# Three gate units of a hybrid encoder layer: part of their DVE side work moved behind the second tile's bank read

## The chip, the cores and the metric

The program runs on all 8 cores of one Trainium2 chip, one batch element per core, with no traffic between cores. The metric is the device time of the slowest core in microseconds (us). TensorE is PE, VectorE is DVE, ScalarE is ACT, GpSimd is POOL; SP only issues DMAs. Each engine executes its own instructions in the order of the program and waits on semaphores for the others.

## The reference, cut to what matters

One encoder layer. Three branches (convolution, windowed attention, memory attention) are each projected to 1024 channels and weighted by a sigmoid gate of the layer's input x; the weighted sum goes through w_o, a normalisation, a gated feed-forward layer and a second normalisation. The change lies in the gates:

```python
gates = jax.nn.sigmoid(gate_logits + b_gate).reshape(B, S, N_BRANCHES, D)
merged = gates[:, :, 0] * y_conv + gates[:, :, 1] * y_attn + gates[:, :, 2] * y_mem
x = layer_norm(DEEPNORM_ALPHA * x + merged @ w_o, ln1_g, ln1_b)
```

Here gate_logits is a slice of x @ w_in, 3 x 1024 columns wide, for 2048 tokens and 1024 input channels.

## The kernel before, in words

The 1024 output channels are handled as four pairs of 128 (dp = 0 to 3). Pair 0 is computed with plain products, mixed into the attention and convolution work (`c_main`, with `c_gate` and `c_out`). Pairs 1 to 3 are computed by `c_unit`, one call for each pair, half of the tokens (Q = 0 or 1, two blocks of 512 tokens) and branch (b = 0, 1, 2). Pairs 1 and 2 run their calls in the order Q outer, b inner, from the loop at L1124 to L1134.

A call of `c_unit` (a *unit*) makes four gate tiles of 128 channels x 512 tokens. The tiles are a 2x2 block matrix product (channel halves by token halves), done with seven half products in place of eight. This needs sums of the operands. The weight sums come from `fold` (L811, three DVE instructions at L813, L814 and L815, bf16, both operands in SBUF): one fold for each unit. The token sums come from `token_sums` (four DVE instructions at L826, 128x2048 bf16, both operands in SBUF; the second and third need the first, the fourth needs the second): one set for each Q, used by all units of this Q. I call them S1 to S4 in the order in which they are made.

A unit puts 11 groups of four matmuls on PE (L238, 128x512 each, 44 in all): seven half products and four branch projections (`branch`). In order, with the bank that each writes: product 1 into x, product 2 into y, projection 11, product 3 onto x, product 4 into z, projection 22, product 5 onto x, projections 21 and 12, product 6 onto x, product 7 onto z. Products 3, 5 and 6 add onto a bank that ACT has just copied, so each of them waits for the ACT copy (L927) of what stood in x before. Product 7 waits for DVE's read of bank z.

On DVE a unit has, in order: the sum of copy and bank y (`plus`, L930, tile 11), the gating of the last tile of the unit before (`gated`, L938), the gating of tile 11, then whatever the list `work` holds, then the read of bank z for the second tile (`plus`, tile 22; this is the read that product 7 waits for), the gating of tile 22, the second read of bank z (`plus`, tile 12, releases z), and the gating of tile 21. Tile 12's tanh and gating stand in the next unit (`c_pend`). On ACT a unit has: copy (L927), tanh of the last tile of the unit before (L934), tanh of tile 11, copy, copy, tanh of tile 22, tanh of tile 21. From the second branch on, each gating is followed by an addition on POOL (L947).

The list `work` carries DVE work for later units. I call the first four units of pair 1 A (Q = 0, b = 0), B (b = 1), C (b = 2) and D (Q = 1, b = 0). In A the list holds B's fold and then S4 of Q = 0 (A's own product 7 needs it); in B it holds C's fold and then S1 and S2 of Q = 1; in C it holds S3 and S4 of Q = 1. D is the first unit that uses the sums of Q = 1.

PSUM has eight banks, handed out in a ring. A unit takes seven.

Of the kernel before, what the change touches and what calls it, by code (L numbers as in the profile page):

```python
# [98 lines left out]
def build_nc():  # L99
    plan = _build(None)[1]  # L100
    return _build(plan)[0]

def _build(plan):
# [133 lines left out]
    def mm(out, lhsT, rhs, start, stop, deps=(), inc=False, onto=False):  # L237
        return pe.run(lambda: nc.tensor.matmul(out, lhsT, rhs, start=start, stop=stop, skip_group_check=onto), deps, inc)  # L238
# [558 lines left out]
    def load_wg(dp, deps):  # L797
        r = dp % 2
        for b in range(3):
            t_wg[dp, b] = load(wgs[r][:, b], w_g_d[:, dp, b], deps)  # L800
            if b == 0:
                t_wo_[dp] = load(wos[r], w_out_d[:, dp])

    def cache_w1(n):
        j0 = w1c["j"]
        w1c["j"] = min(22, j0 + n)
        t = load(w1b_d[j0:w1c["j"]], w_f1_d[j0:w1c["j"]], [pe.tok()])
        for j in range(j0, w1c["j"]):
            w1_raw[j] = t
# [7 lines left out]
    def halves(P, A):  # L817
        return [A[:, P, i, 4 * j:4 * j + 4, :] for i in range(2) for j in range(2)]
# [69 lines left out]
    sg_tok, sg_steps = [None, None], [None, None]  # L888
# [9 lines left out]
    def fold_wg(dp, b, deps):  # L898
        t_ws[dp, b] = fold(wgs[dp % 2][:, b], WS[dp, b], [t_wg[dp, b], deps])

    def c_unit(dp, Q, b, work):
        raw, sums, wo = wgs[dp % 2][:, b], WS[dp, b], wos[dp % 2]
        A11, A12, S3, A22 = halves(Q, xh)
        S1, S2, S4 = (SG[Q][:, i] for i in range(3))
        sa = sg_tok[Q]

        def product(bk, form, rhs, first, deps):
            for kc in range(4):
                w = raw[:, form, kc, :] if form < 4 else sums[:, form - 4, kc, :]
                tk = mm(ps[:, bk, :], w, rhs[:, kc, :], first and kc == 0, kc == 3,  # L910
                        deps if kc == 0 else (), inc=(kc == 3), onto=not first)
            return tk

        def branch(i, j):
            tt = 2 * Q + i
            src = (U0, qT, qmT)[b]
            dep = ([t_sT[tt, c] for c in range(4)], [t_oT[n] for n in range(4 * tt, 4 * tt + 4)],
                   [t_omT[u] for u in range(4 * tt, 4 * tt + 4)])[b]
            bk, dd = banks.alloc(1)
            for kc in range(4):  # L920
                tk = mm(ps[:, bk, :], wo[:, b, kc, j * 128:(j + 1) * 128], src[:, kc, 512 * tt:512 * tt + 512], kc == 0, kc == 3,
                        [dd, t_wo_[dp], dep] if kc == 0 else (), inc=(kc == 3))
            return bk, tk

        def copy(bk, tk):
            buf, free = tiles.pop(0)
            return buf, act.run(lambda: nc.scalar.copy(buf, ps[:, bk, :]), [tk, free])  # L927

        def plus(buf, bk, deps):
            return dve.run(lambda: nc.vector.tensor_tensor(out=buf, in0=buf, in1=ps[:, bk, :], op=ALU.add), deps)  # L930

        def tanh(buf, src, j, deps):
            dc = b * 8 + 2 * dp + j
            return act.run(lambda: nc.scalar.activation(buf, src, AF.Tanh, bias=bgate[:, dc:dc + 1], scale=0.5), [deps, t_bg])  # L934

        def gated(i, j, buf, t_th, o):
            bk, tk = o
            t_y = dve.run(lambda: nc.vector.scalar_tensor_tensor(  # L938
                out=buf, in0=buf, scalar=1.0, in1=ps[:, bk, :], op0=ALU.add, op1=ALU.mult), [tk, t_th])
            banks.release(bk, t_y)  # L940
            tt = 2 * Q + i
            if b == 0:
                c_state[i, j] = (buf, t_y)
                return
            acc, t_acc = c_state[i, j]
            out = acc if b == 1 else merged[dp][:, j, tt * 512:(tt + 1) * 512]
            t = pool.run(lambda: nc.gpsimd.tensor_tensor(out=out, in0=acc, in1=buf, op=ALU.add), [t_acc, t_y])  # L947
            tiles.append((buf, [t]))
            if b == 1:
                c_state[i, j] = (acc, t)  # L950
            else:
                t_mg[dp, tt, j] = t
                tiles.append((acc, [t]))

        x, dx = banks.alloc(1)
        k11, t1 = copy(x, product(x, 0, A11, True, [dx, t_wg[dp, b], t_xt[2 * Q:2 * Q + 2]]))
        last = [f() for f in c_pend[:1]]
        y, dy = banks.alloc(1)
        t_c = plus(k11, y, [product(y, 3, A12, True, [dy]), t1])
        banks.release(y, t_c)  # L960
        for f in c_pend[1:]:
            f(*last)
        del c_pend[:]
        th11 = tanh(k11, k11, 0, [t_c])
        o11 = branch(0, 0)
        k12, t_u = copy(x, product(x, 6, S2, False, [t1, t_ws[dp, b], sa[2]]))
        z, dz = banks.alloc(1)
        t5 = product(z, 4, S1, True, [dz, sa[1]])
        o22 = branch(1, 1)
        gated(0, 0, k11, th11, o11)  # L970
        for f in work:
            f()
        k22, t3 = copy(x, product(x, 5, S3, False, [t_u, sa[3]]))
        t_c22 = plus(k22, z, [t5, t3])
        th22 = tanh(k22, k22, 1, [t_c22])
        gated(1, 1, k22, th22, o22)
        o21 = branch(1, 0)
        o12 = branch(0, 1)
        k21, free = tiles.pop(0)
        th21 = tanh(k21, ps[:, x, :], 0, [product(x, 1, A22, False, [t3]), free])  # L980
        banks.release(x, th21)
        t_p = product(z, 2, S4, False, [t_c22, sa[4]])
        t_c12 = plus(k12, z, [t_p, t_u])
        banks.release(z, t_c12)
        gated(1, 0, k21, th21, o21)
        c_pend.append(lambda: tanh(k12, k12, 1, [t_c12]))
        c_pend.append(lambda th: gated(0, 1, k12, th, o12))
        return t_p
# [134 lines left out]
    for dp in (1, 2):  # L1123
        for Q in range(2):  # L1124
            for b in range(3):
                u_done = pe.tok()
                work = []
                if Q == 0 and b < 2:
                    work.append(lambda: fold_wg(dp, b + 1, [u_done, s_done]))
                if Q == 1 and b == 2:  # L1130
                    work.append(lambda: fold_wg(dp + 1, 0, [u_done]))
                if dp == 1 and Q == 0:
                    work += (sg_steps[0][3:], sg_steps[1][0:2], sg_steps[1][2:])[b]
                c_unit(dp, Q, b, work)  # L1134
        if dp == 1:
            load_wg(3, [pe.tok()])
            cache_w1(3)
# [34 lines left out]
    for b in range(3):  # L1172
        u_done = pe.tok()
        c_unit(3, 0, b, [lambda: fold_wg(3, b + 1, [u_done])] if b < 2 else [])
# [4 lines left out]
    for b in range(3):  # L1179
        c_unit(3, 1, b, [lambda: fold_w1(b)] if b < 2 else [])  # L1180
# [667 lines left out]
```

How the kernel before makes its waits and increments, by code:

```python
    def wait(self, deps):  # L45
        last = {}
        for tok in _flat(deps):
            k = id(tok[1] if tok[0] == "E" else tok[0])
            if k not in last or last[k][-1] < tok[-1]:
                last[k] = tok
        for tok in last.values():
            if tok[0] == "E":
                _, src, v = tok
                k = id(src)
                if self.seen.get(k, 0) >= v:
                    continue
                self.seen[k] = v
                src.needed.add(v)
                if self.plan is not None:
                    self.eng.wait_ge(src.sem, src.vmap[v])
            else:
                sem, val = tok
                k = id(sem)
                if self.seen.get(k, 0) >= val:
                    continue
                self.eng.wait_ge(sem, val)
                self.seen[k] = val
# [1 line left out]
    def run(self, fn, deps=(), inc=True):  # L69
        self.wait(deps)
        ins = fn()
        if inc:
            self.v += 1
            if self.plan is None or self.v in self.plan[self.name]:
                ins.then_inc(self.sem, 1)
                self.real += 1
                self.vmap[self.v] = self.real
            return ("E", self, self.v)
        return None
# [70 lines left out]
    def dma(e, out, in_, slot, deps=()):  # L150
        e.wait(deps)
        e.eng.dma_start(out=out, in_=in_).then_inc(slot.sem, 16)
        slot.count += 16
        return slot.tok()
```

## Time and profile before

| | |
|---|---|
| median of 3 runs | 972.08 us (971.94 to 972.39) |
| the profiled execution: its own time | 972.42 us |
| its span, slowest core (core 3) | 971.4 us (all cores 966.9 to 971.4) |
| PE busy | 937.4 us, 97% of the span |
| DVE busy | 631.5 us, 65% |
| ACT busy | 437.5 us, 45% |
| POOL busy | 260.2 us, 27% |
| chain that ended last | PE 88%, DMA 4%, ACT 3%, DVE 2%, issue 2% |

The span is the time from the first to the last instruction of the core; the execution's own time has 1.0 us around it. A row of the timeline names start and length in us, the engine, the line, what is written and read, how many instructions are merged in the row, and in brackets the idle time before it with what ended it. PE at 97% means that little is to be had except where PE stands still.

### The profile page before, as it was taken

The page shows a single profiled execution, that of the slowest core. Times are in us where ns is not written, and L with a number is a line of the kernel's source. Part 1 is how long each engine was busy: PE and PEld are TensorE (multiplying, and loading weights), DVE is VectorE, ACT ScalarE, POOL GpSimd, SP SyncE. Part 2 cuts the span into 40 slices and gives each one's busy share as a digit, 9 for nine tenths or more (in the row PEclk, how much of TensorE's full clock was granted, in tenths as well). Part 3 has the DMA queues.
Part 4 walks back from the last instruction along what each step waited for, and adds up shares of the span by engine and source line. Part 5 has one row for each costly group of instructions (what it writes and reads, how often), then busy time and mean ns, then how long its engine had stood idle before and what let it go on. Part 6 is the DMA issues. An engine that isn't in the chain of part 4 may idle for free.

```text
span 971.4 us, 16466 instructions; the slowest of 8 cores (966.9 to 971.4 us)
## 1 busy us (share of the span) xinstructions
PE 937.4 (97%) x5501; PEld 437.3 (45%) x5501; DVE 631.5 (65%) x1049; ACT 437.5 (45%) x720; POOL 260.2 (27%) x281
## 2 busy tenths in 40 slices
PE   3999999999999999999999999999999999999996
PEld 1454544553445444444445444444444444444442
DVE  1313476665777757565669798886565666664887
ACT  1125657575663444444457456655110444443111
POOL 3200000111135335343333245543200133333002
PEclk9999999998999999999999999999999999999999
DMA  9998134482439999710668176675533323220312
GB/s 132 163 176 160 24 76 102 64 151 51 66 65 127 119 142 129 103 65 2 131 205 337 31 158 170 165 175 129 173 130 112 111 90 114 85 93 7 131 65 87
DMA packets 39683, 112.12 MB, mean 115 GB/s; under 512 B 4976, under 2 KB 16888, under 8 KB 38608
## 3 DMA queue, kind: packets, MB, share of 16 engines
q0 software_dynamic: 11104, 41.16, 29.2%
q1 hardware_dynamic: 28496, 69.91, 22.7%
q8 instruction: 45, 0.74, 0.3%
q14 instruction: 38, 0.31, 0.1%
HBM read 132.49 MB, written 30.47 MB: 168 GB/s over the span
## 4 chain that ended last, share of the span: by engine, by line
PE 88%; DMA 4%; ACT 3%; DVE 2%; issue 2%; POOL 0%; DVEq 0%; ACTq 0%; POOLq 0%; SPq 0%
PE ps L238 87%; DMA arena<-w_q 2%; DMA arena<-xt 1%; ACT arena L604 1%; DMA gexp_scratch<-arena 1%; PE ps L1283 1%; ACT arena L652 1%; DVE arena L597 0%; ACT arena L607 0%; PE ps L767 0%; PE ps L695 0%; POOL arena L152 0%; ACT arena L731 0%; ACT arena L1521 0%; DVE arena L826 0%
## 5 line engine op out<-in xcount | busy, mean ns | idle before, releaser
L238 PE MATMUL ps<-arena 128*128 128x512 bf16 (+5 forms) x5091 | 921.2, 359 | 23.3 <-DMA arena<-xt 14.6
L238 PEld LDWEIGHTS ps<-arena 128*128 128x128 bf16 (+2 forms) x5091 | 417.2, 98 | 510.1 <-issue 66.8
L1332 ACT COPY arena<-ps 128x512 f32<-128x512 f32 x132 | 76.5, 587 | 132.0 <-PE ps L238 132.0
L1342 POOL TENSOR_TENSOR arena<-arena 128x512 bf16<-128x512 f32 x66 | 89.6, 1358 | 142.0 <-DVE arena L1335 141.9
L1335 DVE TENSOR_TENSOR arena<-arena,ps 128x512 f32<-128x512 f32 x132 | 88.0, 684 | 39.8 <-PE ps L238 39.6
L947 POOL TENSOR_TENSOR arena<-arena 128x512 f32<-128x512 f32 (+1 forms) x48 | 63.8, 1337 | 104.3 <-DVE arena L938 104.1
L1198 ACT ACTIVATE arena<-arena 128x1024 bf16<-128x1024 f32 x26 | 27.5, 1058 | 93.6 <-DVE arena L1647 87.5
L938 DVE SCALAR_TENSOR_TENSOR arena<-arena,ps 128x512 f32<-128x512 f32 x72 | 49.2, 683 | 23.9 <-ACT arena L934 17.1
L1212 POOL TENSOR_TENSOR rs<-mvt,eps_t 128x1 f32<-128x1 f32 x32 | 25.9, 809 | 132.6 <-DVE mvt L1208 90.6
L930 DVE TENSOR_TENSOR arena<-arena,ps 128x512 f32<-128x512 f32 x54 | 37.0, 686 | 35.3 <-ACT arena L927 19.7
L927 ACT COPY arena<-ps 128x512 f32<-128x512 f32 x54 | 31.6, 586 | 55.9 <-PE ps L238 55.9
L152 POOL DMA_DIRECT2D arena<-w_g x21 | 11.3, 546 | 168.5 <-PE ps L238 167.3
L652 ACT ACTIVATE arena<-ps 128x1024 bf16<-128x1024 f32 x46 | 46.6, 1025 | 14.6 <-PE ps L238 14.3
L934 ACT ACTIVATE arena<-arena,bgate_sb 128x512 f32<-128x512 f32 x54 | 39.0, 723 | 31.2 <-DVE arena L930 31.2
L655 DVE TENSOR_TENSOR arena<-arena 128x1024 bf16<-128x1024 bf16 x46 | 33.3, 725 | 29.4 <-ACT arena L652 29.3
L814 DVE TENSOR_TENSOR arena<-arena 128x512 bf16<-128x512 bf16 x53 | 46.4, 875 | 6.6 <-DVE arena L813 1.4
L1220 DVE SCALAR_TENSOR_TENSOR arena<-arena,rs 128x1024 f32<-128x1024 f32 (+1 forms) x32 | 45.7, 1432 | 1.2
L1216 DVE SCALAR_TENSOR_TENSOR arena<-arena,mvt 128x1024 f32<-128x1024 f32 (+1 forms) x33 | 41.9, 1273 | 0.9 <-DVE mvt L1208 0.2
L1338 ACT ACTIVATE arena<-arena 128x512 f32<-128x512 f32 x66 | 41.9, 635 | 0.4 <-DVE arena L1335 0.4
L813 DVE TENSOR_TENSOR arena<-arena 128x1024 bf16<-128x1024 bf16 x53 | 37.7, 711 | 0.2 <-DMA arena<-w_bf_cache 0.2
L359 ACT CAST arena<-ps 128x512 bf16<-128x512 f32 (+1 forms) x32 | 18.3, 572 | 39.8 <-PE ps L238 39.8
L1241 DVE SCALAR_TENSOR_TENSOR arena<-arena,ps 128x1024 f32<-128x1024 f32 x16 | 19.4, 1217 | 14.8 <-PE ps L238 14.7
(120 smaller groups left out, 577.9 us busy)
## 6 DMA issues: line engine op xcount, KB each, us to landing
arena<-w_bf_cache SPq DMA_DIRECT2D x44, 512.0 KB, 4.2
arena<-u_scratch SPq DMA_DIRECT2D x64, 135.0 KB, 3.7
arena<-x SPq DMA_DIRECT2D x16, 512.0 KB, 13.3
y_scratch<-arena SPq DMA_DIRECT2D x16, 512.0 KB, 7.0
arena<-y_scratch SPq DMA_DIRECT2D x16, 512.0 KB, 5.1
out<-arena SPq DMA_DIRECT2D x15, 512.0 KB, 2.6
arena<-w_f POOLq DMA_DIRECT2D x22, 256.0 KB, 4.8
arena<-w_g POOLq DMA_DIRECT2D x9, 512.0 KB, 19.3
```

The source lines that it names most:

```text
L238: return pe.run(lambda: nc.tensor.matmul(out, lhsT, rhs, start=start, stop=stop, skip_group_check=onto), deps, inc)
L652: t_p = act.run(lambda: nc.scalar.activation(flat, bank2(b), AF.Exp, scale=0.125), [tk, PTw_free[rp], btab["t"]])
L814: t2 = dve.run(lambda: nc.vector.tensor_tensor(out=S[:, 2, :], in0=B[:, 2, :], in1=S[:, 0, :], op=ALU.subtract), [t1])
L934: return act.run(lambda: nc.scalar.activation(buf, src, AF.Tanh, bias=bgate[:, dc:dc + 1], scale=0.5), [deps, t_bg])
L938: t_y = dve.run(lambda: nc.vector.scalar_tensor_tensor(out=buf, in0=buf, scalar=1.0, in1=ps[:, bk, :], op0=ALU.add, op1=ALU.mult), [tk, t_th])
L947: t = pool.run(lambda: nc.gpsimd.tensor_tensor(out=out, in0=acc, in1=buf, op=ALU.add), [t_acc, t_y])
L1216: return dve.run(lambda: nc.vector.scalar_tensor_tensor(out=buf, in0=buf, scalar=mvt[:, k % 4, 0:1], in1=tab, op0=ALU.subtract, op1=ALU.mu ...
L1220: return dve.run(lambda: nc.vector.scalar_tensor_tensor(out=dst, in0=buf, scalar=rs, in1=tab, op0=ALU.mult, op1=ALU.add), deps)
L1332: return act.run(lambda: nc.scalar.copy(buf, ps[:, b, :]), deps)
L1335: return dve.run(lambda: nc.vector.tensor_tensor(out=buf, in0=buf, in1=ps[:, b, :], op=ALU.add), deps)
L1338: return act.run(lambda: nc.scalar.activation(buf, src, AF.Silu), deps)
L1342: return pool.run(lambda: nc.gpsimd.tensor_tensor(out=dst, in0=up, in1=gate, op=ALU.mult), deps)
```

## The change

`c_unit` gets a second list, `late`, that it runs after the gating of tile 22, so behind DVE's first read of bank z. The loop uses it for the three units A, B and C only. In A the own S4 stays in front and B's fold moves behind. In B the fold of C stays in front and S1, S2 of Q = 1 move behind. In C, S3 and S4 of Q = 1 move behind. No instruction is added or taken away. Only DVE's order changes.

```diff
-    def c_unit(dp, Q, b, work):
+    def c_unit(dp, Q, b, work, late=()):
...
         t_c22 = plus(k22, z, [t5, t3])
         th22 = tanh(k22, k22, 1, [t_c22])
         gated(1, 1, k22, th22, o22)
+        for f in late:
+            f()
         o21 = branch(1, 0)
         o12 = branch(0, 1)
...
                 if dp == 1 and Q == 0:
-                    work += (sg_steps[0][3:], sg_steps[1][0:2], sg_steps[1][2:])[b]
-                c_unit(dp, Q, b, work)
+                    sums = (sg_steps[0][3:], sg_steps[1][0:2], sg_steps[1][2:])[b]
+                    c_unit(dp, Q, b, work if b else sums, sums if b else work)
+                else:
+                    c_unit(dp, Q, b, work)
```

DVE in units B and C before, from B's first row to D's first. L930 are the reads of banks (`plus`: tile 11, 22, 12 of each unit), L938 the gatings, L813 to L815 a fold, L826 the token sums:

```order
L930 TENSOR_TENSOR arena<-arena,ps 128x512
L938 SCALAR_TENSOR_TENSOR arena<-arena,ps 128x512 x2
L813 TENSOR_TENSOR arena<-arena 128x1024
L814 TENSOR_TENSOR arena<-arena 128x512
L815 TENSOR_TENSOR arena<-arena 128x512
L826 TENSOR_TENSOR arena<-arena 128x2048 x2
L930 TENSOR_TENSOR arena<-arena,ps 128x512
L938 SCALAR_TENSOR_TENSOR arena<-arena,ps 128x512
L930 TENSOR_TENSOR arena<-arena,ps 128x512
L938 SCALAR_TENSOR_TENSOR arena<-arena,ps 128x512
L930 TENSOR_TENSOR arena<-arena,ps 128x512
L938 SCALAR_TENSOR_TENSOR arena<-arena,ps 128x512 x2
```

The last two rows already belong to C. In C the next row before is `L826 ... x2` (S3 and S4) and then the reads. The same stretch of B now:

```order
L930 TENSOR_TENSOR arena<-arena,ps 128x512
L938 SCALAR_TENSOR_TENSOR arena<-arena,ps 128x512 x2
L813 TENSOR_TENSOR arena<-arena 128x1024
L814 TENSOR_TENSOR arena<-arena 128x512
L815 TENSOR_TENSOR arena<-arena 128x512
L930 TENSOR_TENSOR arena<-arena,ps 128x512
L938 SCALAR_TENSOR_TENSOR arena<-arena,ps 128x512
L826 TENSOR_TENSOR arena<-arena 128x2048 x2
L930 TENSOR_TENSOR arena<-arena,ps 128x512
L938 SCALAR_TENSOR_TENSOR arena<-arena,ps 128x512
L930 TENSOR_TENSOR arena<-arena,ps 128x512
L938 SCALAR_TENSOR_TENSOR arena<-arena,ps 128x512 x2
```

The pair at L826 has gone past the read of tile 22 and its gating; it now stands ahead of the read of tile 12, the gating of tile 21, and C's first read. In C now, behind C's own first rows:

```order
L930 TENSOR_TENSOR arena<-arena,ps 128x512
L938 SCALAR_TENSOR_TENSOR arena<-arena,ps 128x512
L826 TENSOR_TENSOR arena<-arena 128x2048 x2
L930 TENSOR_TENSOR arena<-arena,ps 128x512
L938 SCALAR_TENSOR_TENSOR arena<-arena,ps 128x512
L930 TENSOR_TENSOR arena<-arena,ps 128x512
```

Here S3 and S4 have moved in the same way; the last row is D's first read. PE, ACT and POOL keep their order.

## Rows read from the trace of the kernel before

**Rows 1.** What PE waited for, whole span: total us, times, longest us.

```profile
PE ps L238 <- DVE arena L930: 1.3, 1, 1.3
```

**Rows 2.** Timeline of PE, 300 to 500 us.

```profile
304.71 28.65 PE L238 MATMUL ps<-arena 128*128 128x512 bf16 x132
334.67 153.13 PE L238 MATMUL ps<-arena 128*128 128x512 bf16 x708 [1.31 <-DVE arena L930]
```

**Rows 3.** Timeline of DVE, unit A and B's first read.

```profile
317.14 0.69 DVE L930 TENSOR_TENSOR arena<-arena,ps 128x512 f32<-128x512 f32 x1 [1.04 <-PE ps L238]
...
319.62 0.68 DVE L813 TENSOR_TENSOR arena<-arena 128x1024 bf16<-128x1024 bf16 x1
...
321.28 1.22 DVE L826 TENSOR_TENSOR arena<-arena 128x2048 bf16<-128x2048 bf16 x1
322.42 0.68 DVE L930 TENSOR_TENSOR arena<-arena,ps 128x512 f32<-128x512 f32 x1
324.02 0.69 DVE L938 SCALAR_TENSOR_TENSOR arena<-arena,ps 128x512 f32<-128x512 f32 x1 [0.92 <-ACT arena L934]
324.84 0.69 DVE L930 TENSOR_TENSOR arena<-arena,ps 128x512 f32<-128x512 f32 x1
325.44 0.68 DVE L938 SCALAR_TENSOR_TENSOR arena<-arena,ps 128x512 f32<-128x512 f32 x1
326.63 0.69 DVE L930 TENSOR_TENSOR arena<-arena,ps 128x512 f32<-128x512 f32 x1 [0.51 <-PE ps L238]
```

**Rows 4.** Timeline of DVE, units B and C and D's first read.

```profile
328.85 0.68 DVE L813 TENSOR_TENSOR arena<-arena 128x1024 bf16<-128x1024 bf16 x1
...
331.38 2.55 DVE L826 TENSOR_TENSOR arena<-arena 128x2048 bf16<-128x2048 bf16 x2
333.84 0.68 DVE L930 TENSOR_TENSOR arena<-arena,ps 128x512 f32<-128x512 f32 x1
335.44 0.69 DVE L938 SCALAR_TENSOR_TENSOR arena<-arena,ps 128x512 f32<-128x512 f32 x1 [0.92 <-ACT arena L934]
...
337.60 0.69 DVE L930 TENSOR_TENSOR arena<-arena,ps 128x512 f32<-128x512 f32 x1 [0.27 <-PE ps L238]
...
339.81 3.78 DVE L826 TENSOR_TENSOR arena<-arena 128x2048 bf16<-128x2048 bf16 x2
343.51 0.67 DVE L930 TENSOR_TENSOR arena<-arena,ps 128x512 f32<-128x512 f32 x1
...
347.25 0.69 DVE L930 TENSOR_TENSOR arena<-arena,ps 128x512 f32<-128x512 f32 x1 [0.27 <-PE ps L238]
```

**Rows 5.** Timeline of POOL, units B and C.

```profile
329.08 1.57 POOL L947 TENSOR_TENSOR arena<-arena 128x512 f32<-128x512 f32 x1 [8.44 <-DVE arena L938]
336.27 2.50 POOL L947 TENSOR_TENSOR arena<-arena 128x512 f32<-128x512 f32 x2 [5.62 <-DVE arena L938]
339.02 3.48 POOL L947 TENSOR_TENSOR arena<-arena 128x512 f32<-128x512 f32 x2 [0.25 <-DVE arena L938]
```

**Rows 6.** Timeline of ACT, units A to C.

```profile
321.37 0.59 ACT L927 COPY arena<-ps 128x512 f32<-128x512 f32 x1 [1.98 <-PE ps L238]
...
330.86 0.59 ACT L927 COPY arena<-ps 128x512 f32<-128x512 f32 x1 [1.95 <-PE ps L238]
334.62 0.72 ACT L934 ACTIVATE arena<-arena,bgate_sb 128x512 f32<-128x512 f32 x1 [3.17 <-DVE arena L930]
335.25 0.67 ACT L934 ACTIVATE arena<-ps,bgate_sb 128x512 f32<-128x512 f32 x1
...
338.38 0.72 ACT L934 ACTIVATE arena<-arena,bgate_sb 128x512 f32<-128x512 f32 x1 [0.52 <-DVE arena L930]
339.29 0.59 ACT L927 COPY arena<-ps 128x512 f32<-128x512 f32 x1 [0.19 <-PE ps L238]
341.88 0.59 ACT L927 COPY arena<-ps 128x512 f32<-128x512 f32 x1 [2.00 <-PE ps L238]
```

## The prediction, made before the changed kernel ran

> **What bounds the kernel now.** PE is busy 97% of the span, so I went first to the list of what PE waited for. There the reader is to find a wait that belongs to the changed units: one of 1.3 us for a DVE read at L930 [rows 1]. Next I read PE's timeline around it. It shows unbroken matmuls, one gap of 1.31 us that ends at 334.67, and then 153 us without a gap [rows 2]. So no DMA stands behind these units that could swallow a gain or hide a loss: what PE gains or loses here reaches the end of the program.
>
> Then DVE's timeline, with each unit's first read (L930, tile 11) as the ruler. PE brings it about, so from one unit to the next it tells PE's pace. A to B: 326.63 - 317.14 = 9.49 us [rows 3]. I take 9.49 as the undisturbed unit, since no PE wait lies in it; over 44 matmuls that is 0.2157 us each, 0.86 for a product of four. B to C: 337.60 - 326.63 = 10.97, so 1.48 lost (the gap of 1.31 and what it costs to get going). C to D: 347.25 - 337.60 = 9.65, 0.16 lost [rows 3, 4]. In both units the read of tile 22 came late behind `work`: at 333.84 and 343.51, each right behind the token sums [rows 4]. So at most 1.48 + 0.16 = 1.64 us is to be had.
>
> **The change part by part.** Nothing is added or removed, so each part is a question of what is late next. Between DVE's `late` and the next unit's first read stand the read of tile 12 and the gating of tile 21. Two instructions of this kind that follow at once start 0.60 apart (324.84, 325.44) [rows 3], so the next unit's first read comes 1.20 after `late` ends.
>
> *Who waits for the next unit's first read.* Tanh 11 on ACT needs it, 0.78 after the read's start (337.60 to 338.38). Behind that tanh, in ACT's order, stands the copy of bank x, at the earliest 0.63 later (334.62 to 335.25, two tanh in a row); it takes 0.59 [rows 6]. Product 5 on PE waits for that copy, since it adds onto the bank. I take 0.15 from the copy's end to PE, as from the DVE read that ended at 334.52 to PE at 334.67 [rows 2, 4]. Sum: 2.15 after the read's start. When does PE get to product 5? In C: product 7 of B started at 334.67 and lasts 0.86, so C started at 335.53, and product 5 comes after 24 matmuls, 5.18 later, at 340.71; that is 3.11 after the first read at 337.60. So a first read may be 3.11 - 2.15 = 0.96 late for free, and each us beyond is a PE wait at product 5. This is what the move has to be weighed against.
>
> *Unit A.* S4 stays in front and starts where the fold started, 319.62. DVE is free 1.14 later (321.28 to 322.42). Now the copy bounds the read of tile 22: 321.37 + 0.59 + 0.10 (ACT to DVE) = 322.06 [rows 3, 6]. The gating of 22 follows 1.60 later (322.42 to 324.02), at 323.66, and DVE is free at 324.26. The fold takes 1.66 (319.62 to 321.28) with POOL quiet, so tile 12 is read at 325.92 instead of 324.84, and B's first read is at 327.12, 0.49 late. Below 0.96: free. B's product 3 needs the fold. B starts at 326.63 - 2.07 = 324.56 (the distance that C had, 335.53 to 337.60), product 3 stands behind twelve matmuls, at 327.15, and the fold is over about 1.1 us before.
>
> *Unit B.* The gating of 11 and C's fold come 0.49 later. The fold took 2.53 here (328.85 to 331.38), 0.87 more than in A, and POOL's addition at 329.08 lies inside it and is itself stretched from 1.25 (half of 2.50) to 1.57 [rows 4, 5]. I keep 2.53: 329.34 + 2.53 = 331.87 for the read of tile 22, against 333.84 before (the copy allows 330.86 + 0.59 + 0.10 = 331.55). PE would reach product 7 at 334.67 - 1.31 = 333.36, and the read is over by 332.70. The wait of 1.48 is gone. This is the intended gain. Gating of 22 at 333.47, DVE free at 334.07.
>
> Now S1 and S2. How long is the pair there? Alone it occupies DVE 2.46 (331.38 to 333.84). In C it took 3.70 (339.81 to 343.51), with two POOL additions in the same time that needed 3.48 instead of 2.50 [rows 4, 5]. These are the two bounds. At the new place the gating of 22 has just been issued, and POOL's addition follows a gating by 0.83 (335.44 to 336.27): it comes at 334.30, 0.23 after S1 started. So exactly one addition waits behind S1 and comes in ahead of S2. One meeting cost the fold 0.87, so I take 2.46 + 0.87 = 3.33. The old place in B had no meeting, since POOL had finished at 330.65 and the next gating was behind the sums.
>
> The Trainium skill (SBUF — State Buffer, Who interferes with whom) says that a DVE instruction with two SBUF inputs contends with a GpSimd instruction that reads SBUF, that whoever issues first keeps the shared pair for the whole instruction, and that the other fully blocks. By this rule the pair costs one whole addition, about what I take; without it, it would be the free 2.46. The trace speaks for the rule: additions and sums stretch each other in C and not in A.
>
> C's first read would nominally be at 326.63 + 9.49 = 336.12. It comes at 334.07 + 3.33 + 1.20 = 338.60, 2.48 late. PE waits 2.48 - 0.96 = 1.52 at C's product 5.
>
> *Unit C.* With product 5 moved by 1.52, the copy that followed it 4.28 after the first read (337.60 to 341.88) is at 336.12 + 4.28 + 1.52 = 341.92, tile 22 is read 0.69 later at 342.61, and product 7 (PE at about 344.2) does not wait: the 0.16 is gone. Gating of 22 at 344.21, DVE free at 344.81, S3 and S4 take 3.33 again, since POOL's addition follows the gating in the same way; D's first read is at 349.34. Nominal is 336.12 + 9.49 + 1.52 = 347.13, so 2.21 late and a wait of 1.25 at D's product 5. D has no `work`, so the delay ends there.
>
> *Sum.* -1.64 + 1.52 + 1.25 = +1.13 us. Of the profiled execution that makes 971.4 + 1.13 = 972.53 span and 972.42 + 1.13 = 973.55 own time; this execution lay 0.34 above the median of 972.08, so I forecast 973.2.
>
> *Bounds of the unknown.* With P for the pair, the two new waits are P - 1.81 and P - 2.08, together 2P - 3.89. P = 2.46: +1.03, total -0.61. P = 3.70: +3.51, total +1.87. Break-even is P = 2.77. The nearest row is the fold with one addition in it, hence 3.33.
>
> **The rivals.**
>
> *Sums meet no addition.* Total -0.61 (971.5). For it: the start order is close (0.23 us), and S3 and S4 do not need each other, so they might pass without a gap. Against it: in C before, the same two instructions were stretched.
>
> *The full gain.* PE's new lateness is hidden and -1.64 stands (970.4). It needs product 5 not to wait, that is P below 1.81. No pair in the trace is that short; only a fault in my reading of the ACT order would do it.
>
> *Slower beyond what can be told.* The port between DVE and POOL costs more at the new places: both pairs 3.70, and B's fold, now behind the gating in A, 2.53 as in B instead of 1.66. B's first read is then 1.36 late and waits 0.40 at B's product 5; total +1.87 + 0.40 = +2.27 (974.4). Decisive is whether each pair meets the equivalent of two additions. For it: C before did. Against it: A has no additions at all, and in the other units only one gating precedes the pair.
>
> *The change doesn't do what it says.* The wait of 1.31 might not be the sums'. Against it: the read at 333.84 follows them without a gap.
>
> **How the numbers follow.** A change under 0.2% (1.94 us) can't be told from none in a measurement of this kernel. Forecast, +1.1: 0.64, its own range 972.4 to 974.0. No meeting, -0.6: 0.14. Full gain: 0.09. Slower, +2.3: 0.09. Something else, to either side: 0.04. The first three lie within 0.2%, 0.87 together; the rest of 0.04 I split 0.01 to them and 0.03 to a gain that I don't see. That gives same 0.88, slower 0.09, faster 0.03. The range reaches down to the case without a meeting and up into the slow one: 971.1 to 974.4.
>
> **What would show it right or wrong.** Right: PE's wait of 1.31 at L930 gone; in its place two waits of about 1.5 and 1.25 us for an ACT copy at L927, some 11 us apart, in C and D; first reads 9.49 (A to B, plus up to 0.5), and both pairs at L826 about 3.4 long. B's read of tile 22 near 331.9 minus any shift of the core. Wrong: pairs of 2.5 (then it is faster by half a us), no wait at L927, or a wait at B's product 3 for the fold (then the fold moved too far back).

## The result, and the profile after

The changed kernel took 973.69 us in the median of 20 runs, the kernel before 972.0 us. Some executions of either kernel are several per cent slower, with a lower granted clock on some of the cores, and the ratios here compare only the others. The ratio is 1.0019, 95% interval 1.0013 to 1.0026. A second measurement, with 11 runs on the chip on which the last three variants below ran too, gave 1.0010 (1.0001 to 1.0019). The trace, which tells the changed stretch to some hundredths of a us, says +1.08 us, 1.0011. So the change makes the kernel slower by 0.1 to 0.2%, by waits that it creates itself.

The slowest core of the profiled execution is now core 6 (span 971.8 us, own time 972.84 us), and its timeline is shifted against core 3's of before; distances are compared, not positions. First, what PE waited for, whole span of the changed kernel (total us, times, longest). It answers to [rows 1]:

```profile
PE ps L238 <- ACT arena L927: 2.4, 2, 1.3
```

The wait for DVE's bank read at L930 is gone from the list, and an ACT copy at L927 has come in, twice. PE's timeline shows where, against [rows 2]:

```profile
309.82 28.01 PE L238 MATMUL ps<-arena 128*128 128x512 bf16 x129
339.15 9.66 PE L238 MATMUL ps<-arena 128*128 128x512 bf16 x44 [1.32 <-ACT arena L927]
349.87 137.43 PE L238 MATMUL ps<-arena 128*128 128x512 bf16 x636 [1.07 <-ACT arena L927]
```

Two gaps, 10.7 us apart, each ended by an ACT copy. All eight cores show the same two (1.31 to 1.32 and 1.06 to 1.07), as all eight showed the one of 1.31 before.

DVE's timeline of the changed kernel from A's first read to E's (E is the unit behind D), against [rows 3, 4]:

```profile
315.56 0.69 DVE L930 TENSOR_TENSOR arena<-arena,ps 128x512 f32<-128x512 f32 x1 [1.04 <-PE ps L238]
...
320.48 0.69 DVE L930 TENSOR_TENSOR arena<-arena,ps 128x512 f32<-128x512 f32 x1 [1.21 <-ACT arena L927]
...
322.68 0.68 DVE L813 TENSOR_TENSOR arena<-arena 128x1024 bf16<-128x1024 bf16 x1
...
324.35 0.68 DVE L930 TENSOR_TENSOR arena<-arena,ps 128x512 f32<-128x512 f32 x1
...
325.54 0.68 DVE L930 TENSOR_TENSOR arena<-arena,ps 128x512 f32<-128x512 f32 x1
...
330.29 0.68 DVE L930 TENSOR_TENSOR arena<-arena,ps 128x512 f32<-128x512 f32 x1
331.89 0.69 DVE L938 SCALAR_TENSOR_TENSOR arena<-arena,ps 128x512 f32<-128x512 f32 x1 [0.92 <-ACT arena L934]
332.49 3.43 DVE L826 TENSOR_TENSOR arena<-arena 128x2048 bf16<-128x2048 bf16 x2
335.85 0.67 DVE L930 TENSOR_TENSOR arena<-arena,ps 128x512 f32<-128x512 f32 x1
...
337.04 0.67 DVE L930 TENSOR_TENSOR arena<-arena,ps 128x512 f32<-128x512 f32 x1
...
343.22 3.43 DVE L826 TENSOR_TENSOR arena<-arena 128x2048 bf16<-128x2048 bf16 x2
346.57 0.68 DVE L930 TENSOR_TENSOR arena<-arena,ps 128x512 f32<-128x512 f32 x1
...
347.76 0.68 DVE L930 TENSOR_TENSOR arena<-arena,ps 128x512 f32<-128x512 f32 x1
...
356.25 0.69 DVE L930 TENSOR_TENSOR arena<-arena,ps 128x512 f32<-128x512 f32 x1 [0.51 <-PE ps L238]
```

From A's to E's first read it is 356.25 - 315.56 = 40.69 us. Four units without a wait of PE are 4 x 9.49 = 37.96, so 2.73 are lost; before it was 39.61 (its E read stood at 356.75), 1.65 lost. C's first read at 337.04 is 2.50 behind its nominal place (315.56 + 2 x 9.49 = 334.54), and both pairs at L826 occupy DVE for 3.36 and 3.35 before the next read starts.

POOL's timeline, the additions that follow the gating of tile 22 in B and in C, against [rows 5]:

```profile
332.72 2.12 POOL L947 TENSOR_TENSOR arena<-arena 128x512 f32<-128x512 f32 x1 [3.17 <-DVE arena L938]
...
343.44 2.12 POOL L947 TENSOR_TENSOR arena<-arena 128x512 bf16<-128x512 f32 x1 [2.45 <-DVE arena L938]
```

Each starts in its row 0.2 us after the first sum and takes 2.12 instead of 1.25. The times fit an addition that waits for the first sum and then runs ahead of the second: the first sum, 1.13 long where it stands alone, would end at 333.62, and 333.62 + 1.25 = 334.87 against the row's end at 334.84. On ACT, tanh 11 and the copy behind it, in C and D, against [rows 6]:

```profile
337.81 0.72 ACT L934 ACTIVATE arena<-arena,bgate_sb 128x512 f32<-128x512 f32 x1 [0.47 <-DVE arena L930]
338.44 0.56 ACT L927 COPY arena<-ps 128x512 f32<-128x512 f32 x1
...
348.53 0.72 ACT L934 ACTIVATE arena<-arena,bgate_sb 128x512 f32<-128x512 f32 x1 [0.47 <-DVE arena L930]
349.16 0.56 ACT L927 COPY arena<-ps 128x512 f32<-128x512 f32 x1
```

The copy has no idle time before it: it stands in the queue behind a tanh that waited for DVE. In C it ends at 339.00, and PE goes on at 339.15.

### The profile page after: what moved, and what is told of

It is laid out like the page before. It is cut to its first block, busy times and chain, and to the rows that moved or that the text cites. A ratio compares the mean times of both kernels' runs of the same rounds, so it can differ in the third digit from the quotient of the medians.

```text
span 971.8 us, 16467 instructions; the slowest of 8 cores (967.7 to 971.8 us)
## 1 busy us (share of the span) xinstructions
PE 936.6 (96%) x5501; PEld 436.4 (45%) x5501; DVE 631.7 (65%) x1049; ACT 437.7 (45%) x720; POOL 259.8 (27%) x281
## 4 chain that ended last, share of the span: by engine, by line
PE 86%; DMA 4%; issue 3%; DVE 3%; ACT 3%; POOL 0%; DVEq 0%; ACTq 0%; POOLq 0%; SPq 0%
PE ps L238 85%; DMA arena<-w_q 2%; DMA arena<-w_glu 1%; ACT arena L604 1%; DMA arena<-w_bf_cache 1%; DMA gexp_scratch<-arena 1%; PE ps L1287 1%; ACT arena L652 1%; DVE arena L930 0%; DVE arena L597 0%; ACT arena L607 0%; POOL arena L152 0%; PE ps L695 0%; PE ps L767 0%; ACT arena L731 0%
## 5 line engine op out<-in xcount | busy, mean ns | idle before, releaser
L938 DVE SCALAR_TENSOR_TENSOR arena<-arena,ps 128x512 f32<-128x512 f32 x72 | 49.2, 684 | 23.9 <-ACT arena L934 18.1
L930 DVE TENSOR_TENSOR arena<-arena,ps 128x512 f32<-128x512 f32 x54 | 37.0, 686 | 36.0 <-ACT arena L927 21.6
L927 ACT COPY arena<-ps 128x512 f32<-128x512 f32 x54 | 31.5, 584 | 54.3 <-PE ps L238 54.3
L655 DVE TENSOR_TENSOR arena<-arena 128x1024 bf16<-128x1024 bf16 x46 | 33.4, 728 | 29.3 <-ACT arena L652 29.2
L814 DVE TENSOR_TENSOR arena<-arena 128x512 bf16<-128x512 bf16 x53 | 43.8, 827 | 6.6 <-DVE arena L813 1.4
L813 DVE TENSOR_TENSOR arena<-arena 128x1024 bf16<-128x1024 bf16 x53 | 39.8, 751 | 1.9 <-DMA arena<-w_bf_cache 1.9
```

Source lines behind the costliest of these rows:

```text
L813: t1 = dve.run(lambda: nc.vector.tensor_tensor(out=S[:, 0:2, :], in0=B[:, 1:3, :], in1=B[:, 0:2, :], op=ALU.subtract), [dep])
L814: t2 = dve.run(lambda: nc.vector.tensor_tensor(out=S[:, 2, :], in0=B[:, 2, :], in1=S[:, 0, :], op=ALU.subtract), [t1])
L938: t_y = dve.run(lambda: nc.vector.scalar_tensor_tensor(out=buf, in0=buf, scalar=1.0, in1=ps[:, bk, :], op0=ALU.add, op1=ALU.mult), [tk, t_th])
```

## The experiments

Three theories were on trial. Mine: DVE's late work in one unit delays the next unit's first read; tanh 11 and with it the ACT copy come late; PE waits at product 5; some 1.0 us of lateness is free; and a POOL addition that enters between the sums makes the late work longer. The first rival: the late read of bank z, or DVE's backlog as such, holds PE. The second: the pair is that long for a reason other than POOL. All runs are read by the same ruler, A's to E's first read (39.61 before, 40.69 changed, 37.96 with no wait). The first four variants were executed only once or twice each, so their times decide nothing and only their traces are used.

### Only A

```diff
-                    c_unit(dp, Q, b, work if b else sums, sums if b else work)
+                    if b == 0:
+                        c_unit(dp, Q, b, work if b else sums, sums if b else work)
+                    else:
+                        c_unit(dp, Q, b, work + sums)
```

> Only unit A has the new order (its own S4 in front, B's fold behind the gating of tile 22); B and C are as before the change. My theory (a unit's first read may be about 1 us late before PE waits at product 5 for the ACT copy; what stands in front of the read of tile 22 delays product 7): B's first read 0.5 us late and no wait at B's product 5; but B's fold and both sums, still in front, now end 0.5 later, so the old wait at B's product 7 grows from 1.31 to about 1.8. From A's to E's first read 39.61 + 0.5 = 40.1 us. Rival (the moves act independently, each worth its share of the measured total): A alone costs nothing, 39.6.

Measured: 357.31 - 317.20 = 40.11. PE's timeline of this kernel:

```profile
335.22 153.14 PE L238 MATMUL ps<-arena 128*128 128x512 bf16 x708 [1.79 <-DVE arena L930]
```

B's first read is 0.49 late, the old wait has grown by as much, from 1.31 to 1.79, and no wait for an ACT copy has come. A's move is free only as long as nothing long stands in front in B. The rival falls.

### Only B

The same edit with `b == 1`: the fold in front, S1 and S2 behind; A and C as before.

> Only unit B has the new order (S1, S2 behind); A and C as before the change. My theory: the wait at B's product 7 is gone; the pair S1, S2 takes about 3.35 with one POOL addition between; C's first read about 2.2 late, a wait of about 1.1 at C's product 5 for the ACT copy at L927; and because S3, S4 still stand in front in C, the wait at C's product 7 grows from next to nothing to about 1.2. From A's to E's first read 39.61 + 1.0 = 40.6 us. Rival (the new wait in C is the only price): one wait of about 1.1 and none at product 7, 39.2 to 39.3 us.

Measured: 356.51 - 316.16 = 40.35, a quarter us less than I expected: the waits are 1.01 and 1.04, where 1.1 and 1.2 were expected. PE's timeline:

```profile
339.44 3.61 PE L238 MATMUL ps<-arena 128*128 128x512 bf16 x16 [1.01 <-ACT arena L927]
344.09 143.47 PE L238 MATMUL ps<-arena 128*128 128x512 bf16 x664 [1.04 <-DVE arena L930]
```

Both waits are there, the copy in C and, 16 matmuls later, product 7 in C behind S3 and S4. Removing the wait in B without touching C brings two others.

### Only C

The same edit with `b == 2`.

> Only unit C has the new order (S3, S4 behind); A and B as before the change. My theory: the old wait of 1.31 at B's product 7 stays, and one wait of about 1.07 at D's product 5 comes on top, for the ACT copy. From A's to E's first read 39.61 + 1.07 + 0.17 - 0.16 = 40.7 us. Rival (the delay in D is a remainder of the one that began in B): no wait in D, since B and C start as before; 39.5.

Measured: 355.85 - 315.18 = 40.67. PE's timeline:

```profile
332.71 15.70 PE L238 MATMUL ps<-arena 128*128 128x512 bf16 x72 [1.31 <-DVE arena L930]
349.48 137.43 PE L238 MATMUL ps<-arena 128*128 128x512 bf16 x636 [1.07 <-ACT arena L927]
```

The wait in D is 1.07 as in the changed kernel, though nothing was late on DVE when B and C began. So it is made by C's late pair alone and is no remainder of B's.

### One sum behind in C instead of two

```diff
+                if dp == 1 and (Q, b) == (1, 0):
+                    work += sg_steps[1][3:]
                 if dp == 1 and Q == 0:
-                    sums = (sg_steps[0][3:], sg_steps[1][0:2], sg_steps[1][2:])[b]
+                    sums = (sg_steps[0][3:], sg_steps[1][0:2], sg_steps[1][2:3])[b]
```

> As the changed kernel, but in C only S3 stands behind the gating, and S4 stands in D, in front of the read of tile 22, where D's own product 7 needs it. My theory (threshold: the late work may take about 2.1 us in C before PE waits): S3 alone takes 1.2 and meets POOL's addition only at its end, so D's first read is less than 1 us late and D's wait is gone; C's wait of 1.32 stays. From A's to E's first read 40.69 - 1.24 = 39.45 us. Rival (any late sum delays D in proportion): a wait in D of about half, 0.5, 40.1 us.

Measured: 355.27 - 315.80 = 39.47. Only C's gap is left on PE:

```profile
339.39 146.93 PE L238 MATMUL ps<-arena 128*128 128x512 bf16 x680 [1.32 <-ACT arena L927]
```

D's wait is gone altogether, not halved: its first read, at 345.80, is 0.04 late (nominal 315.80 + 3 x 9.49 + 1.49 = 345.76). So some lateness is free. How much comes from lateness against lost time (a gap of PE costs 0.17 more than its row says: 1.48 lost with a gap of 1.31 before). C in the changed kernel: 2.50 late, 1.32 + 0.17 lost, 1.01 free. C with only B changed: read at 337.33, nominal 335.14, 2.19 late, 1.01 + 0.17 lost, 1.01 free.

### POOL's addition held back

In B and C POOL's addition of tile 22 also waits until the late sums have ended. DVE's order and work are those of the changed kernel.

```diff
-        gated(1, 1, k22, th22, o22)
-        for f in late:
-            f()
+        gated(1, 1, k22, th22, o22, (lambda: [[f() for f in late], dve.tok()][1]) if b and late else None)
+        for f in late if not b else ():
+            f()
...
+            held = hold() if hold else None
-            t = pool.run(lambda: nc.gpsimd.tensor_tensor(out=out, in0=acc, in1=buf, op=ALU.add), [t_acc, t_y])
+            t = pool.run(lambda: nc.gpsimd.tensor_tensor(out=out, in0=acc, in1=buf, op=ALU.add), [t_acc, t_y, held])
```

> As the changed kernel, but in B and C POOL's addition of tile 22 waits until the late pair of sums has ended. DVE's work and order are unchanged. Theory of the port (the addition enters between the two sums and holds DVE up): the pairs at L826 shrink from 3.36 to about 2.5, the wait at C's product 5 from 1.32 to about 0.45, that in D from 1.07 to 0.1 or nothing; against the changed kernel -2.0 us, against before about -0.8. Rival (the pair is that long at this place for another reason, as DMA traffic or PE's reads): pairs stay at 3.4 and so do the waits; +1.1 against before, or more, since POOL now finishes later.

Measured: 354.30 - 315.57 = 38.73, 1.96 us less than the changed kernel; ratio to before 0.9991 (0.9981 to 1.0). DVE's two pairs with the reads behind them:

```profile
332.50 2.55 DVE L826 TENSOR_TENSOR arena<-arena 128x2048 bf16<-128x2048 bf16 x2
334.97 0.68 DVE L930 TENSOR_TENSOR arena<-arena,ps 128x512 f32<-128x512 f32 x1
...
342.34 2.35 DVE L826 TENSOR_TENSOR arena<-arena 128x2048 bf16<-128x2048 bf16 x2
344.61 0.68 DVE L930 TENSOR_TENSOR arena<-arena,ps 128x512 f32<-128x512 f32 x1
```

and PE:

```profile
338.27 147.08 PE L238 MATMUL ps<-arena 128*128 128x512 bf16 x680 [0.43 <-ACT arena L927]
```

The pairs fall from 3.36 and 3.35 to 2.47 and 2.27, and C's wait from 1.32 to 0.43. D's is no longer in the rows; 38.73 - 37.96 - 0.60 leaves 0.17 lost there. The same order on DVE is slower than before with POOL's addition between the sums and not slower without it, so the second rival falls. Free lateness once more: C's read at 336.16, nominal 334.55, 1.61 late, 0.43 + 0.17 lost: 1.01.

### The copy ahead of the tanh

```diff
-        th11 = tanh(k11, k11, 0, [t_c])
+        behind_copy = dp == 1 and (Q, b) in ((0, 2), (1, 0))
+        if not behind_copy:
+            th11 = tanh(k11, k11, 0, [t_c])
         o11 = branch(0, 0)
         k12, t_u = copy(x, product(x, 6, S2, False, [t1, t_ws[dp, b], sa[2]]))
+        if behind_copy:
+            th11 = tanh(k11, k11, 0, [t_c])
```

> As the changed kernel, but in C and D ACT's copy of bank x (tile 12) stands ahead of the tanh of tile 11. DVE's late sums are unchanged. Theory of the order on ACT (the copy is late because the tanh ahead of it waits for DVE's late first read): the wait at C's product 5 falls from 1.32 to 0.2 to 0.4 (the tanh of the unit before still stands ahead of the copy), that in D vanishes; against before about -1.1 us. Rival (the late read of bank z, which frees that bank, or DVE's backlog as such holds PE): the waits stay, under this or another name, +1.1 against before.

Measured: 353.14 - 314.84 = 38.30, 2.39 us less than the changed kernel; ratio to before 0.9995 (0.9985 to 1.0005), which agrees with the trace's 38.30 - 39.61 = -1.31 us (0.9987) within the interval and doesn't by itself tell it from no change. DVE's pair in B is as long as ever and C's first read as late as ever (336.32, nominal 333.82, 2.50 late):

```profile
331.78 3.42 DVE L826 TENSOR_TENSOR arena<-arena 128x2048 bf16<-128x2048 bf16 x2
335.13 0.67 DVE L930 TENSOR_TENSOR arena<-arena,ps 128x512 f32<-128x512 f32 x1
...
336.32 0.68 DVE L930 TENSOR_TENSOR arena<-arena,ps 128x512 f32<-128x512 f32 x1
```

But ACT's copy in C no longer waits for tanh 11. It follows the tanh of the unit before, which waits for DVE's read at 335.13:

```profile
335.90 0.72 ACT L934 ACTIVATE arena<-arena,bgate_sb 128x512 f32<-128x512 f32 x1 [2.42 <-DVE arena L930]
336.52 0.57 ACT L927 COPY arena<-ps 128x512 f32<-128x512 f32 x1
```

PE runs from 309.75 to 484.19 with no gap in its rows:

```profile
309.75 174.44 PE L238 MATMUL ps<-arena 128*128 128x512 bf16 x806
484.52 15.70 PE L238 MATMUL ps<-arena 128*128 128x512 bf16 x72 [0.33 <-ACT arena L934]
```

The ruler still shows 38.30 - 37.96 = 0.34 lost. It is what the tanh of the unit before leaves: the copy ends at 337.09, so PE can go on at 337.24, and without a wait it would be at product 5 at 333.82 + 3.11 = 336.93. That is 0.31 in C, in the 0.2 to 0.4 of the expectation, and by the same working 0.04 in D. Waits this short don't show in PE's rows. With the same lateness on DVE in C and the same late release of bank z, PE loses 0.34 and not 2.73. So it is the place of the copy in ACT's order. The rival of bank z falls.

### One sum at a time

```diff
+    spread = {(0, 0): ((), ()), (0, 1): ((), (0,)), (0, 2): ((1,), (2,)), (1, 0): ((3,), ())}
...
-                if dp == 1 and Q == 0:
-                    sums = (sg_steps[0][3:], sg_steps[1][0:2], sg_steps[1][2:])[b]
-                    c_unit(dp, Q, b, work if b else sums, sums if b else work)
+                if dp == 1 and (Q, b) in spread:
+                    front, late = spread[Q, b]
+                    c_unit(dp, Q, b, work + sg_steps[0][3:] * (Q == b == 0) + [sg_steps[1][i] for i in front], [sg_steps[1][i] for i in late])
```

> The four token sums of Q = 1 one by one: S1 behind the gating in B, S2 in front in C, S3 behind in C, S4 in front in D (D's product 7 needs it); A as before the change. Theory (each place has about 1 us of slack behind and 3.5 us in front, and one sum fits): no PE wait from A to E, 37.96 us + at most 0.2 from A's to E's first read, so -1.5 us against before and -2.6 against the changed kernel. Rival (the sums cost PE time wherever they stand in these units): waits of about half a us each remain, no change against before.

Measured: 352.66 - 314.68 = 37.98 us, 0.02 above four undisturbed units; 970.08 us in the median against 972.24, ratio 0.9983 (0.9973 to 0.9993), which is 1.65 us and just what the trace says (-1.63). The expectation's line held in full: no PE gap from A to E.

```profile
309.81 173.91 PE L238 MATMUL ps<-arena 128*128 128x512 bf16 x805
484.05 16.13 PE L238 MATMUL ps<-arena 128*128 128x512 bf16 x74 [0.33 <-ACT arena L934]
```

The four sums on DVE, each with the bank read behind it:

```profile
331.31 1.22 DVE L826 TENSOR_TENSOR arena<-arena 128x2048 bf16<-128x2048 bf16 x1
332.44 0.68 DVE L930 TENSOR_TENSOR arena<-arena,ps 128x512 f32<-128x512 f32 x1
...
335.88 1.57 DVE L826 TENSOR_TENSOR arena<-arena 128x2048 bf16<-128x2048 bf16 x1
338.65 0.69 DVE L930 TENSOR_TENSOR arena<-arena,ps 128x512 f32<-128x512 f32 x1 [1.19 <-ACT arena L927]
340.86 1.22 DVE L826 TENSOR_TENSOR arena<-arena 128x2048 bf16<-128x2048 bf16 x1
341.99 0.68 DVE L930 TENSOR_TENSOR arena<-arena,ps 128x512 f32<-128x512 f32 x1
...
345.39 1.62 DVE L826 TENSOR_TENSOR arena<-arena 128x2048 bf16<-128x2048 bf16 x1
348.09 0.69 DVE L930 TENSOR_TENSOR arena<-arena,ps 128x512 f32<-128x512 f32 x1 [1.07 <-ACT arena L927]
```

The sums behind (331.31, 340.86) cost 1.13 of DVE each, since the addition waits behind them and there is no second sum to wait for it. The sums in front do meet an addition, and take 1.57 and 1.62 instead of 1.22, but they still leave DVE over 1 us idle before the read. This version beats both kernels, and PE has no wait left in this stretch.

### The changed kernel again

> The changed kernel once more, on the same chip and in the same rounds as the three others. By its trace it loses 1.1 us against the kernel before (units A to E, 40.69 against 39.61); its times said 1.85. If the trace tells all, the ratio is 1.0011; if something outside of these units costs too, 1.0019.

Measured: 1.0010 (1.0001 to 1.0019), and 355.36 - 314.68 = 40.68 by the ruler. This agrees with the trace. The first interval, from 1.0013, lies just above the trace's 1.0011 and above the forecast of +1.13 us, 1.0012. From the PE gap near 488 us on, the eight cores take 483.7 us in the mean before and 483.9 after, with 483.3 to 484.6 and 483.3 to 484.3 among them, so no further cost can be read there, and the two intervals overlap. Ahead of A the cores of one execution differ by more than the whole effect (before, the gap at L930 ended between 330.04 and 334.67). What made the first set dearer stays open.

## Why the prediction was right

**The gain.** The wait at B's product 7 went, worth 1.48, and the 0.16 in C. Confirmed: no gap at L930 is left after the change. That there was 1.64 to be had in all is shown by the version with one sum at a time, which has 1.63 of it. The read of tile 22 in B stood 330.29 - 315.56 = 14.73 after A's first read, and 331.87 - 317.14 = 14.73 was forecast.

**A's move.** B's first read 0.49 late: 325.54 - 315.56 = 9.98, so 0.49. Free in the changed kernel, as said; the run with A alone shows the condition, a short list in front in B.

**The new bound.** The sum named ACT's copy behind tanh 11, product 5, and 0.96 us of free lateness. Three waits of different length gave 1.01 each, and the swap on ACT showed that the order is the cause. The 0.05 is mostly the way from the read to PE, 2.15 in the forecast and 339.15 - 337.04 = 2.11 in the trace.

**The pair's length.** The choice of 3.33 between 2.46 and 3.70 decided the sign, since break-even was 2.77. It measured 3.36 and 3.35. Reading the order of issue (the sum 0.2 ahead of the addition) was what settled it, and holding the addition back showed it: 2.47 and 2.27. The price of one meeting, 0.87 from the fold, was 0.89 for S1 and S2. For S3 and S4, which don't need each other, 3.33 came out by luck: the free length is 2.27 and not 2.46, the meeting cost 1.08 and not 0.87, and the two errors of 0.2 cancel. The prediction also called a whole addition "about what I take". It isn't: a whole one is 1.25, which would give pairs of 3.71 and 2 x 3.71 - 3.89 - 1.64 = +1.89 us in all.

**The size.** Forecast +1.13, by the trace +1.08; lost in C and D 2.77 forecast, 2.73 found (D 1.25 forecast, 1.24 found; C 1.52 and 1.49). The wait rows read 1.32 and 1.07, not 1.5 and 1.25 as I wrote in the last part: there I gave lost time where the row gives the gap, which is 0.17 shorter each time. The measured median moved by 1.7 us in the first set and 0.8 to 1.0 in the second, on both sides of the forecast.

**The rivals.** No meeting with an addition: not so here, but it is what the held addition made (-0.88 by the ruler, -0.61 forecast for this case). Full gain: reached only by other placements. Slower, +2.3: didn't come; the fold in A stayed at 1.67 (322.68 to 324.35) and each pair met one addition, not two.

## What to carry to other kernels

Before work is moved behind a wait, ask who waits for what comes after its new place: the next user of the same engine's queue may have less slack than the old one had. Here the place in front bore some 3.5 us of DVE work (in B, fold and pair took 333.84 - 328.85 = 4.99 and PE lost 1.48; in C, 3.70 and 0.16) and the place behind only 1.9 in B and 2.1 in C (the free 1.01 and what DVE had idle), so one sum behind was free and two were not. Where the instructions of two engines hold each other up, as those of DVE and POOL did here, two long ones in a row let the other engine's instruction in between them; a single one at the same place, started ahead of the addition, didn't pay for it.

## What the runs showed of the hardware

An addition on POOL that is issued while DVE runs a two-input bf16 sum gets its turn at the end of that instruction even when DVE's next sum depends on nothing (S3 and S4 in C: 3.35 occupied with the addition, 2.27 without). It cost DVE 0.89 us between dependent sums and 1.08 between independent ones, of 1.25 that the addition takes alone. The other way round, a sum that starts while an addition is in progress ends later: 1.57 and 1.62 against 1.22 in the two sums in front of the last variant. A PE gap costs 0.17 us more of pace than its row shows (1.31 to 1.48 before, 1.32 + 1.07 to 2.73 after), and the loss of some 0.3 in C, with the copy ahead of the tanh, has no row at all.
